# Causal masks of an attention stage: from matmuls on TensorE to minima on VectorE

## What was changed

The mask matmuls (`ident_r` by `tri_t`) that added -1e30 to the masked scores are gone. The exponentials of the diagonal blocks are taken of unmasked scores, and VectorE then takes the minimum of each 128x128 diagonal block of probabilities with a tile that holds 0 where the mask lies and 3e38 elsewhere. TensorE's weigh matmuls and GpSimd's sums of a diagonal quad wait for that. In VectorE's stream the minima of step `s` of a group stand behind the unit of place `2s + 4`, those of the last step behind all units; the reduction that combines a block's row maxima keeps its place between the units.

```diff
+            def mask(s):
+                b = block_of[s // 2]
+                dve.wait_ge(exp_done, s + 1)
+                for half in range(2):
+                    own = 2 * (s % 2) + half
+                    blk = probs[:, s % RING, half, own * P:(own + 1) * P]
+                    if row(b) == 0 and own == 1:
+                        nc.vector.memset(probs[:, s % RING, half, 0:P], 0.0)
+                    last = nc.vector.tensor_tensor(blk, blk, keep_t[:], ALU.min)
+                last.then_inc(mask_done, 1)
...
             for g in range(NGROUP):
-                units = units_in(g)
                 needed = unit_base[starting(g + 1)[-1] + 1] if starting(g + 1) else 0
-                for k in units:
-                    if k < needed:
+                waiting = [b for b in starting(g + 1)]
+                for place in range(STEPS * 2 + 1):
+                    for k in units_after(g, place):
+                        if waiting and k >= needed:
+                            for b in waiting:
+                                combine(b)
+                            waiting = []
                         unit(k)
-                for b in starting(g + 1):
+                    s = STEPS * g + (place - 4) // 2
+                    if place >= 4 and place % 2 == 0 and on_diagonal(s // 2):
+                        mask(s)
+                for b in waiting:
                     combine(b)
-                for k in units:
-                    if k >= needed:
-                        unit(k)
+                for s in range(STEPS * g + STEPS - 1, STEPS * g + STEPS):
+                    if on_diagonal(s // 2):
+                        mask(s)
                 join_after(g)
...
                 own = 2 * (s % 2) + half
                 keys = slice((4 * c + own) * P, (4 * c + own + 1) * P)
-                wide = j == 0 and own == 1
-                at = 0 if c < j or wide else own * P
+                at = 0 if c < j else own * P
                 out = st[:, s % 2, half, at:TILE]
                 nc.tensor.matmul(out, k_all[h % 2][:, keys], q_all[:, b % AHEAD, at:TILE], start=True, stop=False)
-                last = nc.tensor.matmul(out, k_one[h % 2][0:KR, keys], q_one[0:KR, b % AHEAD, at:TILE], start=False, stop=(c < j))
-                if c == j:
-                    cols = slice(0, 2 * P) if wide else slice(P, 2 * P)
-                    last = nc.tensor.matmul(st[:, s % 2, half, at:(own + 1) * P], ident_r[:], tri_t[:, cols], start=False, stop=True)
+                last = nc.tensor.matmul(out, k_one[h % 2][0:KR, keys], q_one[0:KR, b % AHEAD, at:TILE], start=False, stop=True)
...
                 pe.wait_ge(exp_done, s + 1)
+                if c == j:
+                    pe.wait_ge(mask_done, 2 * b + s % 2 + 1)
...
                 pool.wait_ge(exp_done, 2 * n + 2)
+                if on_diagonal(n):
+                    pool.wait_ge(mask_done, 2 * block_of[n] + 2)
```

More of the change, by code:

```diff
@@ L634, in phase_attend @@
     SPREAD_READY = 12
-    MASKS_READY = 16
+    MASKS_READY = 15
     NO_MAX = -3.0e38
+    KEEP = 3.0e38
     def head(b):
@@ L733, in phase_attend @@
         tri = m.sb("tri", [P, TILE])
-        tri_t_raw = m.sb("tri_t_raw", [P, 2 * P])
-        tri_t = m.sb("tri_t", [P, 2 * P], F32R)
+        keep_t = m.sb("keep_t", [P, P])
         ident_r = m.sb("ident_r", [P, P], F32R)
@@ L767, in phase_attend @@
         exp_done = m.sem("exp_done")
+        mask_done = m.sem("mask_done")
         pv_done = m.sem("pv_done")
@@ L865, in _ @@
             nc.gpsimd.memset(tri[:], 0.0)
-            nc.gpsimd.memset(tri_t_raw[:], 0.0).then_inc(tri_ready, 1)
+            nc.gpsimd.memset(keep_t[:], KEEP).then_inc(tri_ready, 1)
             pool.wait_ge(tri_ready, 1)
@@ L869, in _ @@
                                     pattern=[[-1, P]], channel_multiplier=1).then_inc(tri_ready, 1)
-            nc.gpsimd.affine_select(out=tri_t_raw[:], in_=tri_t_raw[:], compare_op=ALU.is_ge, fill=-BIG, base=-P,
-                                    pattern=[[1, 2 * P]], channel_multiplier=-1).then_inc(tri_ready, 1)
+            nc.gpsimd.affine_select(out=keep_t[:], in_=keep_t[:], compare_op=ALU.is_ge, fill=0.0, base=0,
+                                    pattern=[[1, P]], channel_multiplier=-1).then_inc(tri_ready, 1)
             chain = Chain(pool, sum_chain)
@@ L933, in exps @@
                 for half in range(2):
-                    at = 0 if j == 0 and s % 2 == 0 else (2 * (s % 2) + half) * P
+                    at = (2 * (s % 2) + half) * P
                     last = nc.scalar.activation(probs[:, s % RING, half, at:TILE], st[:, s % 2, half, at:TILE], ACT.Exp, bias=bias)
@@ L974, in _ @@
             dve.wait_ge(tri_ready, 3)
-            link(nc.vector.tensor_copy(tri_t[:], tri_t_raw[:]))
             dve.wait_ge(setup_pe, 1)
```

## What the kernel has to compute

```python
def fox_block(q, k, v, fq, fk, q_pos, k_pos):
    s = jnp.einsum('bqhd,bkhd->bhqk', q, k, preferred_element_type=jnp.float32) * ATTN_SCALE
    s = s + (jnp.transpose(fq, (0, 2, 1))[..., :, None] - jnp.transpose(fk, (0, 2, 1))[..., None, :])
    mask = k_pos[None, :] <= q_pos[:, None]
    s = jnp.where(mask[None, None], s, -jnp.inf)
    p = jax.nn.softmax(s, axis=-1)
    return jnp.einsum('bhqk,bkhd->bqhd', p.astype(v.dtype), v)
```

## Baseline

| | before |
|---|---|
| time, median of 3 runs (lowest to highest) | 3500.85 us (3499.09 to 3501.47) |
| the profiled execution's own time | 3499.25 us |
| its span | 3497.7 us |
| TensorE busy | 3248.9 us (93%) |
| VectorE busy | 1769.4 us (51%) |
| ScalarE busy | 1123.4 us (32%) |
| GpSimd busy | 1371.3 us (39%) |
| granted TensorE clock, mean, of full speed | 0.956 |

### Profiler output for the unedited kernel

One profiled execution on the slowest core, in us unless ns is written; L12 is line 12 of the kernel. 1 busy time (PEld: TensorE's weight loads), 2 busy tenths in 40 slices (PEclk: granted clock), 3 DMA queues, 4 the chain that ended last, 5 costly groups with the idle time before them and its releaser, 6 DMA issues. The chain is left out here.

```text
span 3497.7 us, 47532 instructions
## 1 busy us (share of the span) xinstructions
PE 3248.9 (93%) x16720; PEld 2318.0 (66%) x16720; DVE 1769.4 (51%) x2947; ACT 1123.4 (32%) x1532; POOL 1371.3 (39%) x1273
## 2 busy tenths in 40 slices
PE   8999999697973999999999999999799999959998
PEld 5777777582722666666666666666488888848876
DVE  4333323262515667666667676666335433435554
ACT  4222222141310455555554555455411211110111
POOL 1000000133330798988888888888400000000000
PEclk9999999897975999999999999999899999979999
DMA  5333343499995314141414132210411121066664
GB/s 180 131 127 133 124 154 132 151 354 359 381 361 119 80 27 96 30 94 39 92 37 86 45 78 59 64 34 10 139 49 48 60 84 48 28 193 195 196 211 148
DMA packets 239923, 435.30 MB, mean 124 GB/s; under 512 B 63543, under 2 KB 107576, under 8 KB 237663
## 3 DMA queue, kind: packets, MB, share of 16 engines
q1 hardware_dynamic: 216327, 362.34, 33.9%
q0 software_dynamic: 20768, 68.17, 5.1%
q10 hardware_dynamic: 2656, 2.62, 0.2%
HBM read 314.19 MB, written 119.03 MB: 124 GB/s over the span
## 5 line engine op out<-in xcount | busy, mean ns | idle before, releaser
L992 DVE TENSOR_REDUCE at_max_parts<-at_mx 128x1 f32<-128x512 f32 x896 | 612.6, 690 | 170.8 <-PE at_mx L1066 156.5
L931 ACT ACTIVATE at_probs<-at_st,at_gap 128x1024 f32<-128x1024 f32 x448 | 498.4, 1115 | 373.1 <-PE at_st L1094 372.4
L897 POOL TENSOR_TENSOR at_pair_sum<-at_probs 128x1024 f32<-128x1024 f32 x224 | 537.4, 2399 | 134.4 <-ACT at_probs L931 112.4
L1114 PE MATMUL at_o_ps<-at_probs,at_v 128*64 128x512 f32 (+3 forms) x2304 | 488.8, 563 | 0.0
L1066 PE MATMUL at_mx<-at_k_one,at_q_top 71*128 71x512 f32 (+3 forms) x1152 | 466.7, 407 | 17.5 <-DMA at_k_all<-scratch_k_parts 7.6
L1093 PE MATMUL at_st<-at_q_all,at_k_all 128*128 128x512 f32 (+3 forms) x1152 | 449.4, 390 | 4.3 <-ACT at_probs L931 1.6
L1094 PE MATMUL at_st<-at_q_one,at_k_one 67*128 67x512 f32 (+3 forms) x1152 | 440.7, 383 | 0.0
L1114 PEld LDWEIGHTS at_o_ps<-at_probs,at_v 128*64 128x64 f32 x2304 | 178.8, 137 | 260.7 <-issue 217.7
L898 POOL TENSOR_TENSOR at_quad_sum<-at_pair_sum 128x512 f32<-128x512 f32 x224 | 305.5, 1364 | 17.6
L93 PE MATMUL ga_acc<-ga_h_high,ga_w_high 128*128 128x512 f32 x768 | 299.8, 390 | 0.0
L95 PE MATMUL ga_acc<-ga_h_high,ga_w_low 128*128 128x512 f32 x768 | 299.7, 390 | 0.0
(11 more groups left out here) (318 smaller groups left out, 5114.9 us busy)
## 6 DMA issues: line engine op xcount, KB each, us to landing
dc_pages<-in_cache_k_dram SPq DMA_DIRECT2D x128, 256.0 KB, 5.8
dc_pages<-in_cache_k_dram POOLq DMA_DIRECT2D x128, 256.0 KB, 5.3
dc_pages<-in_cache_v_dram SPq DMA_DIRECT2D x128, 256.0 KB, 8.0
dc_pages<-in_cache_v_dram POOLq DMA_DIRECT2D x128, 256.0 KB, 5.4
scratch_h_t<-pj_h_t SPq DMA_DIRECT2D x8, 2048.0 KB
scratch_q_parts<-pj_stage SPq DMA_DIRECT2D x32, 512.0 KB, 3.4
scratch_k_parts<-pj_stage SPq DMA_DIRECT2D x32, 512.0 KB, 2.7
at_q_all<-scratch_q_parts SPq DMA_DIRECT2D x128, 128.0 KB
```

Source lines behind the costliest of these rows:

```text
L897: chain.link(nc.gpsimd.tensor_tensor(pair, first, second, ALU.add))
L931: nc.scalar.activation(probs[:, s % RING], st[:, s % 2], ACT.Exp, bias=bias).then_inc(exp_done, 1)
L992: nc.vector.tensor_reduce(max_parts[:, b % AHEAD, t, c:c + 1], mx[:, n % 2, 0:width], AX_X, ALU.max).then_inc(bank_done, 1)
L1114: last = nc.tensor.matmul(o_ps[half * HD:(half + 1) * HD, b % 2, at:TILE], v[:, h % 2, 4 * c + own], probs[:, s % RING, half, at:TILE], st ...
```

## Measured

New time over old: 1.003, so close to no change.

The changed kernel takes 3510.31 us (median of 11 runs, 3506.17 to 3517.95), the kernel before 3500.85 us in the 11 runs beside them (3494.17 to 3505.29). The ratio is 1.003, with a 95% interval of 1.0021 to 1.004: slower by 0.3%, some 9.5 us.

A forecast was written before the change was run, and what follows sets the result against it. In the attention stage TensorE runs almost without a gap, with VectorE close behind. First-quad minima at +21 us and third-quad ones at -4 us sum to +17 us: 3517 us, 8 in 10 between 3496 and 3534.

The forecast's parts named there:

- TensorE's saving: Attention stage: removing 256 mask matmuls, each worth about 0.11 us because they overlap, saves TensorE at most 28 us.
- The other side that the prediction named: Minima nearer 0.15 us, hidden by slack; TensorE keeps half of 28 us, ending at 3487 us; over 0.2% faster: 0.18.
- The price of a minimum: On VectorE: 0.38 us per 128x128 minimum, from a quarter of its 1472 ns 128x512 sum; 1.5 us per diagonal quad.
- Minima behind the units "cost nothing": Third-quad diagonals (40 of 64): minima under the weigh phase are free, TensorE gets back about 0.1 us each: -4 us.
- Minima among the units: First-quad diagonals (24 of 64): minima in the score phase delay TensorE 0.87 us per group: +21 us.
- the slack of 0.28 us: Score phase, first-quad diagonals: VectorE's third last unit ends 0.28 us before TensorE's last unit starts, absorbing part of 1.5 us.

## Looking back

### Why the prediction was right in its sign and wrong in its parts

In short, for what follows: a row is one of a head's eight tiles of 512 queries, and its keys come in quads of 512, the last of them on the diagonal. TensorE works in groups of three quads, first a score phase, in which VectorE reduces a "unit" of row maxima after each half step, then a weigh phase. In each head the diagonal quads of rows 0, 3 and 6 come first in their group, and their minima stand among the units; those of rows 1, 2, 4, 5 and 7 come third, and their minima stand behind the units. One group of each head holds the diagonals of rows 0 and 1, the others hold one diagonal or none. VectorE also joins GpSimd's sums of probabilities, from which TensorE makes the denominators.

**What set the outcome.** The change was forecast to make the kernel 16 us slower and made it 9.5 us slower (3510.31 against 3500.85 us), inside the stated range. The cause is that each minimum reads two tiles of SBUF and stands still until the GpSimd instruction that is running ends: 0.28 us when none runs, up to 2.47 us when one does, 0.70 us in the mean. Of the 256 minima 97 began while GpSimd was running, and every one of them ended 0.15 to 0.27 us behind its instruction. VectorE's small reductions, which read one tile of SBUF, took at most 0.19 us, also the 38 of 64 that lay wholly inside a GpSimd instruction. (No run gave the minimum itself a single input in SBUF.) VectorE then reaches the joins and the units late, and TensorE waits. With the minima replaced by constant writes at the same places, which leaves the mask out, the kernel took 3487.85 us, against 3502.65 us of the kernel before in the runs beside it (ratio 0.9958, 0.9944 to 0.9972). So TensorE's relief was worth 14.8 us with the writes in the minima's places, and the minima cost 3510.31 - 3487.85 = 22.5 us. (The difference of the two is 7.7 us and not 9.5, because the kernel before took 3500.85 us in one set of runs and 3502.65 us in the other.) With GpSimd's longest sum cut in two the longest minimum fell from 2.47 to 1.38 us, and the loss in the weigh phases of row 4's groups from 4.2 to 0.1 us; the kernel as a whole took 3520.82 us, for a reason that no run isolates.

The Trainium skill has this on its page "SBUF — State Buffer", in "Who interferes with whom": a VectorE instruction with two SBUF inputs contends with a GpSimd instruction that reads SBUF, and (in "SBUF: two separate sides") whichever starts first holds the shared ports for its whole instruction. By that rule a minimum ends shortly after the sum it met; the trace agrees, with 1.34 us for one that was issued at 1985.09 beside a sum that ended at 1986.28, and that ended itself at 1986.43.

**TensorE's saving: half of its bound.** The forecast's "at most 28 us", 256 masks of 0.11 us, held as a bound. A group with one diagonal gave back 0.15 to 0.22 us with the constant writes, instead of 4 x 0.11 = 0.45. In the groups whose third quad is diagonal that is because VectorE's units, at 0.69 us each before and after, pace the end of the score phase: there, in nearly every one, one of TensorE's last two units starts 0.05 us after VectorE has freed its bank (the end of the reduction of the unit two places earlier). In the groups of rows 3 and 6 TensorE's last unit comes about 0.28 and 1.5 us after that, and what kept the saving small there stays open. The other side that the prediction named (minima of 0.15 us, hidden, half of the 28 us kept, 3487 us) is what the constant writes of 0.165 us measured: 3487.85 us.

**The price of a minimum: the step that failed first.** It was forecast as 0.38 us, scaled from VectorE's 128x512 join, of which a quarter is 0.37. But the join also reads two tiles of SBUF beside a busy GpSimd, and its mean of 1472 ns is mostly waiting. The trace of before shows it in the spread of the joins (durations in ns, min/median/max):

```profile
L1006 DVE TENSOR_TENSOR at_quad_sum<-at_quad_sum x96: 680/1582/2656, 1174.6 to 2482.9; 128x512 f32<-128x512 f32 x96
```

A join that meets no sum takes 0.68 us, and waiting doesn't shrink with the size. A minimum is not 0.38 us but either 0.28 or the rest of a sum.

**Minima behind the units "cost nothing": wrong, and the larger half of the loss.** The weigh phase was seen as free time of VectorE. But the joins of the row before stand in it behind the minima, and TensorE's denominators wait for the joins. With the minima of the third quads alone the kernel took 3499.96 us, 12.1 us over the one without minima; the weigh phases lost 6.6 us in the groups of rows 0 and 1 and 4.3 us in those of row 4. For all third quads the forecast was -4 us; in the changed kernel the weigh phases lost 10.9 us, and the score phases of the groups with a third quad alone gained 5.8 us, so these came to +5.1 us.

**Minima among the units: +21 us forecast, +2.1 us measured** (score phases: +2.5 in the groups of rows 0 and 1, +1.1 in row 3, -1.4 in row 6). The kernel with these minima alone took 3496.22 us, faster than before the change; its same score phases came to -0.6 us. Two things were missed. In the groups of row 3 GpSimd has nothing to add until the minima are done, so these are short: four took 0.96 us in one group, where 1.5 us were forecast, and such a group lost 0.13 us in the mean instead of 0.87. And the groups of row 6 are not like the one that the slack of 0.28 us was read from. That one has twelve units in its score phase, theirs have at most seven, so VectorE has time to spare: some of their minima met a sum (1.38 us), and all eight together still gained 1.4 us with minima, against 1.5 us with constant writes. The groups of rows 0 and 1, where the first minimum met a sum (1.06 us in the mean), lost most, but 0.31 us each against the kernel before instead of 0.87, and only together with the minima behind the units: without those they came to -0.2 us in all.

So the sum of +21 and -4 was near the mark by luck: +2.1 and +5.1 were measured in the traces, one term far too high and the other of the wrong sign. The sign of the whole and the range came out right, but the larger part of the loss lay where the forecast had a gain.

### What to carry to other kernels

Price a VectorE instruction with two SBUF operands by what GpSimd runs beside it: its own work, or the rest of a GpSimd instruction, for the small minima here as for the joins of four times their size. If a row of such an instruction in the profile is far longer than its columns ask for, as the joins here, it holds waiting, and must not be scaled. And before work is called free behind a phase, look down that engine's own order for what comes next and who waits for it.

### What the runs showed of the hardware

- A 128x128 minimum on VectorE, with two inputs in SBUF: 0.22 to 0.29 us where no GpSimd instruction was running at its start, up to 2.47 us beside GpSimd's 128x1024 sums of 2.41 us in the mean, up to 1.38 us where those were issued as two of 1.32 us. The profile counts this waiting as busy time of VectorE, so no wait row names GpSimd.
- Constant writes of the same block took 165 ns, all 256 of them, beside the same GpSimd sums; reductions from PSUM stayed at 690 ns.
- The wait goes the other way, too: GpSimd's 128x128 copy took 0.29 us in the group of row 3 and 0.75 us where it began at 1981.84, during a join that ended at 1982.44.
- Cutting a GpSimd sum of 128x1024 in two cost 2 x 1317 - 2412 = 222 ns in the means, which hold such waits.
